# Feed-forward as two-by-two blocks with seven products, activations kept in DRAM as sums

**Profiler page.** The page is one execution under the profiler, slowest core; times in us unless marked ns, Lnnn a source line. Parts: engine busy times, 40 slices in busy tenths (PEclk is TensorE's granted clock), DMA queues, the critical chain, the costliest instruction groups (busy, mean ns, idle before and its releaser), DMA issues. The chain is left out here.

```text
span 2792.8 us, 48391 instructions
## 1 busy us (share of the span) xinstructions
PE 2555.8 (92%) x21166; PEld 2313.1 (83%) x21166; DVE 1143.4 (41%) x1977; ACT 794.1 (28%) x1267; POOL 257.6 (9%) x279
## 2 busy tenths in 40 slices
PE   5998799978996789996999999998899999999998
PEld 4996698847994455546999999986799999999998
DVE  4445666443335667634122324344442222222223
ACT  4324222211124344452121213114331222122211
POOL 1001333203102233310000000000000000000000
PEclk7997899978997999998999999999899999999999
DMA  8320100045121211265111115013011111111111
GB/s 295 103 78 21 18 4 4 4 158 113 49 62 48 73 46 61 76 231 194 46 46 46 46 46 149 9 46 129 23 38 47 53 46 46 46 46 46 46 46 70
DMA packets 179075, 192.05 MB, mean 69 GB/s; under 512 B 18230, under 2 KB 163041, under 8 KB 173768
## 3 DMA queue, kind: packets, MB, share of 16 engines
q1 hardware_dynamic: 168051, 124.97, 15.2%
q0 software_dynamic: 9888, 61.87, 6.2%
q10 hardware_dynamic: 926, 2.12, 0.2%
HBM read 165.28 MB, written 28.00 MB: 69 GB/s over the span
## 5 line engine op out<-in xcount | busy, mean ns | idle before, releaser
L3486 PE MATMUL ps<-ff_hidden_high,ff_high 128*128 128x352 f32 x768 | 247.7, 323 | 0.0
L3487 PE MATMUL ps<-ff_hidden_low,ff_high 128*128 128x352 f32 x768 | 246.6, 321 | 0.0
L3488 PE MATMUL ps<-ff_hidden_high,ff_low 128*128 128x352 f32 x768 | 246.4, 321 | 0.0
L451 PE MATMUL ps<-xf_h,ff_high 128*128 128x352 f32 x720 | 232.3, 323 | 2.1 <-DVE ff_low L440 2.1
L452 PE MATMUL ps<-xf_l,ff_high 128*128 128x352 f32 x720 | 230.8, 321 | 0.0
L453 PE MATMUL ps<-xf_h,ff_low 128*128 128x352 f32 x720 | 230.6, 320 | 0.0
L3086 PE MATMUL ps<-xn_h,me_gate_w_high 128*128 128x352 f32 x576 | 187.1, 325 | 5.1 <-DVE me_gate_w_low L3152 5.1
L3087 PE MATMUL ps<-xn_l,me_gate_w_high 128*128 128x352 f32 x576 | 185.8, 323 | 0.0
L3088 PE MATMUL ps<-xn_h,me_gate_w_low 128*128 128x352 f32 x576 | 185.5, 322 | 0.0
L3595 DVE TENSOR_TENSOR x<-x,ps 128x1056 f32<-128x1056 f32 x64 | 80.3, 1254 | 224.8 <-PE ps L3488 224.8
L3589 DVE TENSOR_TENSOR ff_hidden_low<-ff_act,ff_hidden_high 128x1056 fp32r<-128x1056 f32 x32 | 40.3, 1259 | 306.9 <-ACT ff_hidden_high L3561 306.9
(11 more groups left out here) (716 smaller groups left out, 6272.4 us busy)
## 6 DMA issues: line engine op xcount, KB each, us to landing
ff_raw<-in_w_ff SPq DMA_DIRECT2D x64, 512.0 KB, 4.0
me_gate_w_raw<-in_w_in SPq DMA_DIRECT2D x23, 512.0 KB, 3.9
pj_raw<-in_w_in SPq DMA_DIRECT2D x13, 512.0 KB, 4.6
xn_high<-xn_h POOLq DMA_DIRECT2D x1, 4224.0 KB, 14.5
xn_low<-xn_l POOLq DMA_DIRECT2D x1, 4224.0 KB, 25.4
xn_h<-xn_high POOLq DMA_DIRECT2D x1, 4224.0 KB, 16.7
xn_l<-xn_low POOLq DMA_DIRECT2D x1, 4224.0 KB, 26.8
xn_h<-xn_high SPq DMA_DIRECT2D x1, 4224.0 KB, 13.2
```

The lines of the kernel that those rows point to most:

```text
L451: e.matmul(o, W.hi[:, z, k, :], rh[:, k, n], start=k == ks[0], stop=False)
L3486: e.matmul(o, W.hi[:, u % NSPL, 2 * k + z, :], hh[:, r, ns], start=k == 0, stop=False)
L3487: e.matmul(o, W.hi[:, u % NSPL, 2 * k + z, :], hl[:, r, ns], start=False, stop=False)
L3488: mm = e.matmul(o, W.lo[:, u % NSPL, 2 * k + z, :], hh[:, r, ns], start=False, stop=k == GB - 1)
```

**Old kernel.**

| what | value |
|---|---|
| median of 3 runs | 2802.61 us |
| span of the profiled execution | 2792.8 us |
| TensorE busy with matmuls | 2555.8 us, 92% |
| VectorE busy | 1143.4 us, 41% |
| ScalarE busy | 794.1 us, 28% |
| GpSimd busy | 257.6 us, 9% |
| granted TensorE clock, 2400 to 2700 us | 1.00 |
| DMA, mean over the span | 69 GB/s |
| feed-forward weights | 64 loads of 512 KB, 4.0 us from issue to landing |
| first matmul of the feed-forward | 2036.03 us |

**Computes.**

```python
D_MODEL = 1024
D_FF = 4 * D_MODEL

def mem_ffn(x, mk, mv, g_x, w_q, q_g, w_o, g_f, w1, w2):
    ...
    x = x + o @ w_o
    h = jnp.square(jax.nn.relu(rms_norm(x, g_f) @ w1))
    return x + h @ w2
```

**Patch.** The feed-forward is computed by Strassen's scheme in the form with seven products and fifteen sums (Winograd's): the tokens are cut into two halves of 528 columns (NH), the weights into two-by-two blocks. Seven products P1 to P7, each of four blocks of 128 channels, replace eight; each one multiplies a block or a sum of blocks of the weights by a block or a sum of blocks of the activations, and the products are added up in PSUM and by VectorE into the four outputs. A product is 24 matmuls of 264 columns, in the order P1, P6, P2, P7, P5, P4, P3; seven products are a unit, and there are 16 units of the up projection followed by 16 of the down projection, no longer interleaved. The splitting into high and low parts stays.

The seven operands of the up projection are formed once, at the start of the stage, by GpSimd and VectorE, over the first 704 columns and then the rest; the first product waits for the whole of its operand. In each up unit VectorE forms the four outputs and three sums of them and they are stored to DRAM (1,056 KB and 792 KB); in the down projection the seven operands of each of four groups of 1,024 hidden channels are loaded again, one by one (1,056 KB each), and split by ScalarE and VectorE. The sums of weights are formed by VectorE for each unit (four passes of 512 columns), and the split weights of a product lie in a ring of three. `hidden_after` says after which product ScalarE and VectorE split which hidden operand; `stage` on the load queue says what each load waits for. In the cross-attention stage the splitting of the first chunk's normalised activations and of the first weights is left out, and the first weights are loaded in three halves of 512 KB.

```diff
...
+HALVES = 3
+RINGW = 3
+NPAIR = 4 * D // P // 2
+NU = 2 * NPAIR
+P1, P6, P2, P7, P5, P4, P3 = range(7)
+KEPT = (0, 5, 1, 3, 4, 6, 2)
...
+def hidden_after(q):
+    out = []
+    for n in range(28):
+        g, i = divmod(n, 7)
+        at = 7 * (NPAIR + 4 * g - 1) + i + 2
+        if n in (1, 2):
+            at += n
+        if n in (3, 4, 5, 6):
+            at = 7 * NPAIR + n - 2
+        if at == q:
+            out.append(n)
+    return out
...
+    staged = [alloc(f"staged{b}", O + 16 * NH * b, [P, 4, NH]) for b in range(2)]
...
+    wsrc = {P1: lambda u: A(u, 0, 0), P6: lambda u: tmp[1][:, :, :], P2: lambda u: A(u, 0, 1), P7: lambda u: A(u, 1, 0),
+            P5: lambda u: tmp[0][:, :, :], P4: lambda u: A(u, 1, 1), P3: lambda u: tmp[2][:, :, :]}
+    flat = K.ps[:, :, :].rearrange("p b n -> p (b n)")
+    bank = lambda u, ab: flat[:, 1024 * ((3 * u + ab) % 4) + 512 - NH // 2:1024 * ((3 * u + ab) % 4) + 512 + NH // 2]
+    SLOT = {P1: 0, P2: 0, P6: 1, P7: 1, P4: 1, P5: 2, P3: 2}
...
+    stage_of = lambda n: 0 if n < 3 else (n - 3) % 2
...
+            def half(n):
+                u, j = divmod(n, 2)
+                v, b = divmod(n - HALVES, 2)
+                e.wait_ge(s_wl, 7 * v + (P7 if b == 0 else P4) + 1)
+                e.wait_ge(s_ws, 4 * v + 4)
+                e.dma_start(raw[:, n % HALVES, :, :], weight_half(K, u, j)).then_inc(s_in[n % HALVES], 16)
+            def store(u):
+                g, k = divmod(u, 4)
+                e.wait_ge(s_o, u + 1)
+                e.dma_start(kept[:, g, 0:4, k, :], outA[:, u % 2, :, :]).then_inc(s_sa[u % 2], 16)
+                e.dma_start(kept[:, g, 4:7, k, :], outB[:, :, :]).then_inc(s_sb, 16)
+            def stage(n):
+                g, i = divmod(n, 7)
+                if n == 0:
+                    e.wait_ge(s_sa[0], 16 * (NPAIR // 2))
+                elif n == 4:
+                    e.wait_ge(s_sa[1], 16 * (NPAIR // 2))
+                    e.wait_ge(s_sb, 16 * NPAIR)
+                elif n < 4:
+                    e.wait_ge(s_x2, n)
+                else:
+                    e.wait_ge(s_x2, n - 1)
+                e.dma_start(staged[stage_of(n)][:, :, :], kept[:, g, KEPT[i], :, :]).then_inc(s_st[stage_of(n)], 16)
+            for u in range(NU):
+                if 1 <= u <= NPAIR:
+                    store(u - 1)
+                if 2 * u + 3 < 2 * NU:
+                    half(2 * u + 3)
+                if 2 * u + 4 < 2 * NU:
+                    half(2 * u + 4)
+                if u == NPAIR - 1:
+                    for n in range(4):
+                        stage(n)
+                if u >= NPAIR:
+                    g, m = divmod(u - NPAIR, 4)
+                    if u == NPAIR:
+                        for n in range(4, 9):
+                            stage(n)
+                    elif m == 3 and g < 3:
+                        for n in range(7 * (g + 1) + 2, min(7 * (g + 2) + 2, 28)):
+                            stage(n)
+        @block.gpsimd
+        def _(e):
+            c = PARTS[0]
+            e.wait_ge(s_n, 1)
+            e.tensor_tensor(whole(P5)[:, :, c], whole(P7)[:, :, c], whole(P1)[:, :, c], ALU.subtract).then_inc(s_T1, 1)
+            e.wait_ge(s_T1, 1)
+            e.tensor_tensor(whole(P6)[:, :, c], whole(P3)[:, :, c], whole(P5)[:, :, c], ALU.subtract).then_inc(s_T2, 1)
+            e.tensor_tensor(whole(P7)[:, :, c], whole(P3)[:, :, c], whole(P7)[:, :, c], ALU.subtract).then_inc(s_T3, 1)
+            e.wait_ge(s_T2, 1)
+            e.tensor_tensor(whole(P4)[:, :, c], whole(P2)[:, :, c], whole(P6)[:, :, c], ALU.subtract).then_inc(s_T4, 1)
         @block.tensor
         def _(e):
...
+            def product(q):
+                u, i = divmod(q, 7)
+                o, r = bank(u, SLOT[i]), q % RINGW
+                for z in range(2):
+                    cols = slice(NH // 2 * z, NH // 2 * z + NH // 2)
+                    for k in range(4):
+                        first = k == 0 and i in (P1, P6, P5)
+                        e.matmul(o[:, cols], wring[:, r, 0, k, :], high(i)[:, k, cols], start=first, stop=False, skip_group_check=True)
+                        e.matmul(o[:, cols], wring[:, r, 0, k, :], low(i)[:, k, cols], start=False, stop=False, skip_group_check=True)
+                        mm = e.matmul(o[:, cols], wring[:, r, 1, k, :], high(i)[:, k, cols], start=False, stop=k == 3, skip_group_check=True)
+                mm.then_inc(s_mm, 1)
...
+            def room(u, i):
...
+                if i == P2:
+                    e.wait_ge(s_td, 7 * v + P1 + 1)
+                if i == P7:
+                    e.wait_ge(s_td, 7 * v + P6 + 1)
+                if i == P4:
+                    e.wait_ge(s_td, 7 * v + P7 + 1)
+                if i == P3:
+                    e.wait_ge(s_td, 7 * v + P5 + 1)
...
+            for q in range(NQ):
+                u, i = divmod(q, 7)
+                e.wait_ge(s_wl, q + 1)
+                if u == 0:
+                    e.wait_ge(s_x1, i + 1)
+                elif u >= NPAIR and (u - NPAIR) % 4 == 0:
+                    e.wait_ge(s_x2, 7 * ((u - NPAIR) // 4) + i + 1)
+                room(u, i)
+                product(q)
...
+            def weights_high(q):
+                if q >= NQ:
+                    return
+                u, i = divmod(q, 7)
+                if i in (P1, P2, P4):
+                    n = 2 * u + (i != P1)
+                    e.wait_ge(s_in[n % HALVES], 16 * (n // HALVES + 1))
+                else:
+                    e.wait_ge(s_ws, 4 * u + {P5: 1, P6: 2, P7: 3, P3: 4}[i])
+                if q >= RINGW:
+                    e.wait_ge(s_mm, q - RINGW + 1)
+                e.activation(wring[:, q % RINGW, 0, :, :], wsrc[i](u), ACT.Copy).then_inc(s_wh, 1)
+            def operand_high(i, z):
+                e.activation(high(i)[:, :, PARTS[z]], whole(i)[:, :, PARTS[z]], ACT.Copy).then_inc(s_hA, 1)
+            def hidden_high(n):
+                g, i = divmod(n, 7)
+                b = stage_of(n)
+                e.wait_ge(s_st[b], 16 * (1 + sum(stage_of(l) == b for l in range(n))))
+                e.wait_ge(s_mm, 7 * (NPAIR + 4 * g - 1) + i + 1)
+                e.activation(high(i), staged[b][:, :, :], ACT.Copy).then_inc(s_xh2, 1)
...
+            for q in range(NQ):
+                u, i = divmod(q, 7)
+                if u < NPAIR and i == P1:
+                    e.wait_ge(s_mm, q + 1)
+                    if u:
+                        e.wait_ge(s_tv, 5 * (u - 1) + 5)
+                    e.activation(t1[:, :], bank(u, 0), ACT.Copy).then_inc(s_ta, 1)
+                if u < NPAIR and i == P2:
+                    e.wait_ge(s_mm, q + 1)
+                    if u >= 2:
+                        e.wait_ge(s_sa[u % 2], 16 * (u // 2))
+                    e.activation(outA[:, u % 2, 0, :], bank(u, 0), ACT.Relu).then_inc(s_ta, 1)
                     e.drain()
...
+                    e.activation(outA[:, u % 2, 0, :], outA[:, u % 2, 0, :], ACT.Square).then_inc(s_ha, 1)
+                weights_high(q + RINGW)
+                for n in hidden_after(q):
+                    hidden_high(n)
+            def sums_near(u):
+                if u:
+                    e.wait_ge(s_wl, 7 * (u - 1) + P5 + 1)
+                for j in range(2):
+                    n = 2 * u + j
+                    e.wait_ge(s_in[n % HALVES], 16 * (n // HALVES + 1))
+                e.tensor_tensor(tmp[0][:, :, :], A(u, 1, 0), A(u, 1, 1), ALU.add).then_inc(s_ws, 1)
+                e.wait_ge(s_ws, 4 * u + 1)
+                e.tensor_tensor(tmp[1][:, :, :], tmp[0][:, :, :], A(u, 0, 0), ALU.subtract).then_inc(s_ws, 1)
+            def sums_far(u):
+                if u:
+                    e.wait_ge(s_wl, 7 * (u - 1) + P3 + 1)
+                e.tensor_tensor(A(u, 1, 0), A(u, 0, 0), A(u, 1, 0), ALU.subtract).then_inc(s_ws, 1)
+                e.wait_ge(s_ws, 4 * u + 2)
+                e.tensor_tensor(tmp[2][:, :, :], A(u, 0, 1), tmp[1][:, :, :], ALU.subtract).then_inc(s_ws, 1)
+            def weights_low(q):
+                if q >= NQ:
+                    return
+                u, i = divmod(q, 7)
+                e.wait_ge(s_wh, q + 1)
+                e.tensor_tensor(wring[:, q % RINGW, 1, :, :], wsrc[i](u), wring[:, q % RINGW, 0, :, :].bitcast(F32), ALU.subtract).then_inc(s_wl, 1)
+            def operand_low(i, z, count):
+                c = PARTS[z]
+                e.wait_ge(s_hA, count)
+                mm = e.tensor_tensor(low(i)[:, :, c], whole(i)[:, :, c], high(i)[:, :, c].bitcast(F32), ALU.subtract)
+                if z:
+                    mm.then_inc(s_x1, 1)
+            def hidden_low(n):
+                e.wait_ge(s_xh2, n + 1)
+                i = n % 7
+                e.tensor_tensor(low(i), staged[stage_of(n)][:, :, :], high(i).bitcast(F32), ALU.subtract).then_inc(s_x2, 1)
...
+                if i == P5:
+                    e.wait_ge(s_tv, 5 * u + 2)
```

(256 more changed lines are left out.)

133 lines of the change are left out of this document (33 added, 100 removed).

**Forecast.** The prediction took TensorE to bound the kernel where the change acts: 72 us removed from its path against 93 us of added waits, so 2824 us, range 2784 to 2862, with chance 0.66 of slower.

**Outcome.** Run time went up by 2.1%.

The changed kernel takes 2860.52 us (median of 4 runs, 2851.37 to 2864.52) against 2799.77 us before: the ratio is 1.0209, with a 95% interval of 1.0186 to 1.0233. It is slower by about 61 us; forecast were 21.

The account below looks back on a forecast made before the run.

Parts of the forecast that it names:

- the four terms: Whole feed-forward: waits at the start, from up to down, at later group changes and in the up half, together 93 us.
- the change from up to down: Between the halves: operands go through DRAM, three loads share one buffer, VectorE waits in program order; 30 us lost.
- the later group changes: Down half: the same operand loads at three later group changes, two buffers deep; 9 us each, 27 us lost.
- The term saved: TensorE's feed-forward matmuls: 5,376 of 264 columns at about 0.123 us, 663 us instead of about 735; 72 us removed.
- The up half: Up projection: a weight load behind 1.85 MB of stores and the weight sums close a loop; 14 us lost.
- The start: Before the first product: whole normalised operand, chained GpSimd subtractions, ScalarE rounding and VectorE subtraction needed; 22 us lost.

**Why the direction was right and the size too small.**

**Main cause.** The seven-product scheme does make TensorE's work shorter: its matmuls take 652.7 us instead of 733.1, 80.4 us less. The kernel is slower, 2860.5 against 2799.8 us, because 141.3 us of new waits (with the lower clock after them) stand against that. More than half of them, 76.5 us, is the trip of the hidden operands through DRAM and what waits behind it, and it decides the sign: with the stores and loads left out and every pass of the engines kept, the kernel took 2780.0 us, 0.6% less than before the change instead of 2.1% more.

**The forecast said slower by 21 us; it was slower by 61.** The step that failed is the size of the added waits: the four terms were 93 us in sum and measured 141.3. The two terms of the trip through DRAM, the change from up to down and the later group changes, have most of the miss, 57 us forecast and 90.4 measured. The causes it named were for the most part the right ones; where they were not is said at each term. The term saved was too small too, 72 instead of 80.4, which by luck hid about a sixth of the miss.

**Saved: forecast 72 us, measured 80.4.** The pace of 264 columns was put at 0.123 us, by the slope between 352 and 288 columns; it is 0.1214 us, which makes 10 us over 5,376 matmuls. The 4,608 matmuls of 352 columns were taken at 735 us, though 0.159 us each makes 733.

**The up half: forecast 14 us, measured 22.4.** The reason given, a weight load that stands behind 1.85 MB of stores and closes a loop with VectorE's sums, holds. In an up unit of the changed kernel the queue's issues and VectorE's first sum show it:

```profile
2210.59 0.37 SPq L3526 DMA_DIRECT2D hidden_operands<-ff_hidden  x1
2211.00 0.50 SPq L3527 DMA_DIRECT2D hidden_operands<-ff_hidden_sums  x1
2211.60 4.36 SPq L3521 DMA_DIRECT2D ff_raw<-in_w_ff  x2
...
2220.55 0.69 DVE L3719 TENSOR_TENSOR ff_weights_s<-ff_raw 128x512 f32<-128x512 f32 x1 [3.25 <-DMA ff_raw<-in_w_ff]
```

The load is issued right behind the stores and VectorE goes on about 9 us later; the median of all such loads is 4.8 us. VectorE works in program order, so its next read of PSUM is late, and the last product of the unit waits 1.1 to 2.2 us in units 2 to 14. With the load issued ahead of the stores the units took 20.4 us instead of 22.0 and the kernel 24.8 us less. With VectorE's weight sums left out in its place, the units took 20.4 us too. The Trainium skill, in "DMA: Bandwidth & Descriptors", section "Two DMAs through the same engine are not ordered", says that within one queue of a DMA engine descriptors start in the order in which they stand; the 48.8 us of VectorE's idle time that the swap took away agree.

**From up to down: forecast 30 us, measured 48.3.** The waits were named: one buffer for the first three loads, a last store behind them, VectorE waiting in program order. The splitting passes were sized well (2.1 and 2.5 us assumed, 1.96 and 2.36 measured), and 5 us for a load is the median of all 28 (5.0). But the transfers that VectorE stands still for here take about twice that:

```profile
2414.09 33.02 SPq L3540 DMA_DIRECT2D ff_staged<-hidden_operands  x4
...
2423.50 1.96 ACT L3666 ACTIVATE ff_operand_high<-ff_staged 128x2112 fp32r<-128x2112 f32 x1 [10.59 <-DMA ff_staged<-hidden_operands]
...
2425.49 2.36 DVE L3747 TENSOR_TENSOR ff_operand_low<-ff_staged,ff_operand_high 128x2112 fp32r<-128x2112 f32 x1 [11.86 <-ACT ff_operand_high L3666]
...
2447.15 0.43 SPq L3526 DMA_DIRECT2D hidden_operands<-ff_hidden  x1
2447.63 0.51 SPq L3527 DMA_DIRECT2D hidden_operands<-ff_hidden_sums  x1
...
2458.18 0.71 DVE L3799 COPY ff_hidden_sums<-ps 128x528 f32<-128x528 f32 x1 [11.41 <-DMA hidden_operands<-ff_hidden_sums]
```

The first load stands behind 1.85 MB of stores and two weight loads, issued from 2409.0 on, and lets ScalarE start 9.4 us after its own issue; VectorE meanwhile stands for 11.86 us in its program before the operand, with a read of PSUM behind it that is ready. The last store goes out at 2447.15, behind four loads that were issued one after another over 33 us, and VectorE waits 11.41 us for it before it copies a finished product. Its place behind the loads made up about 3 us of that, as VectorE had set its data by 2444.3; it goes on 10.5 us after the part of 792 KB was issued. With no store and no load 15.8 us of the 48.3 stay.

**The later group changes: forecast 27 us, measured 42.1.** The forecast put this term down to the loads, and that is only half of it. With no store and no load 21.5 us go and 20.6 us stay. At the first of these changes the weight load is issued behind seven loads of operands, and VectorE stands still for it:

```profile
2545.95 29.29 SPq L3540 DMA_DIRECT2D ff_staged<-hidden_operands  x7
2575.34 1.18 SPq L3521 DMA_DIRECT2D ff_raw<-in_w_ff  x2
...
2581.62 0.69 DVE L3719 TENSOR_TENSOR ff_weights_s<-ff_raw 128x512 f32<-128x512 f32 x1 [4.29 <-DMA ff_raw<-in_w_ff]
```

That the 20.6 us come from the splitting itself, with the lower clock after its waits, 1.96 us on ScalarE and 2.36 us on VectorE for each operand beside VectorE's read of PSUM (0.70) and weight part (0.69), is what those passes make likely; no run left the splitting out, so this half stays open.

**The start: forecast 22 us, measured 28.5 more than before.** The forecast counted GpSimd's chained subtractions among what the first product needs. The first product's operand is none of their results. VectorE waits for the first subtraction only, which was done at 2043.8 us, 12 us before the VectorE pass behind that wait. What they cost was not named: while GpSimd worked, VectorE's first four weight sums took 3.5 to 3.6 us each, 14.4 us together, against 0.69 us for one elsewhere. With the GpSimd passes on VectorE, at 1.62 us each, the sums took 0.69 us and the first product came 5.5 us sooner. The rest of the start is read from the trace of the changed kernel only: a serial chain of normalising, summing, rounding and subtracting on ScalarE and VectorE.

**A cost in three of the terms that the sum didn't hold.** Behind the longer waits TensorE runs at the lower of its two clocks, 1.2 GHz instead of 2.4: behind the wait at the start its first matmuls begin 0.22 us apart instead of 0.1214, and the granted clock is a mean of 0.65 and 0.86 of the full one in the two stretches of the start, 0.75 around the change from up to down and 0.95 over the group changes. In the up units, with waits of 1.1 to 2.2 us, it stays 1.00. A product whose 24 matmuls start within 2.79 us at the full clock takes up to 5.2 us behind a long wait; over the start, the change to the down half and the group changes that excess is 3.7, 7.6 and 10.2 us, by this estimate about 21 of the 141.3 us. It follows the waits: without stores and loads the clock is 0.94 around the change to the down half.

**What to carry to other kernels.**

A scheme that saves matmuls by more sums and more traffic pays only if the new waits cost less than the matmuls saved, here 141 us against 80. Price them by the waits of the engine that executes its program in order, not by its busy share: here VectorE was busy for 210 of 308 us and still held up TensorE. Put a load that an engine will stand still for ahead of the stores in its queue; the same bytes in the other order were worth 24.8 us. When several waits are added up, add what the longer ones cost TensorE afterwards in clock, about 21 us in this kernel. Take the size of a transfer that an engine stands still for from one that is issued behind others: here 9.4 and 10.5 us for transfers whose like had medians of 5.0 and 7.0.

**What was new about the hardware.**

A VectorE pass over two operands of 512 columns in SBUF took 3.53 to 3.64 us instead of 0.69 us while GpSimd made passes of 3.17 to 3.60 us over two SBUF operands of its own. Each of the four VectorE passes ended 0.5 us after one of GpSimd's four passes did, and with GpSimd idle all four took 0.68 to 0.69 us. The Trainium skill, in "SBUF — State Buffer", section "Who interferes with whom", says that a VectorE instruction with two SBUF inputs contends with a GpSimd instruction that reads SBUF; the run with those passes moved off GpSimd agrees: the VectorE passes fell from 14.4 to 2.7 us together.
